# Three norms and one set of operand splits of a hybrid decoder block: who subtracts, when the root is loaded, what TensorE does while it waits

### Which function is being tuned?

```python
def hybrid_decoder(x, c, ...):                     # x (1, 1024, 1024), float32
    mod = silu(c) @ w_ada + b_ada                  # nine vectors: shift, scale, gate of three layers
    h = modulate(rms_norm(x, g_ffn1), sh1, sc1)
    x = x + 0.5 * gt1 * (silu(h @ w1_a) * (h @ w3_a)) @ w2_a       # first feed-forward layer
    h = modulate(rms_norm(x, g_mix), sh2, sc2)
    x = x + gt2 * hybrid_mixer(h, ...)             # short convolution beside a state-space layer
    h = modulate(rms_norm(x, g_ffn2), sh3, sc3)    # the third norm
    x = x + 0.5 * gt3 * (silu(h @ w1_b) * (h @ w3_b)) @ w2_b       # second feed-forward layer
    return rms_norm(x, g_final)                    # the last norm
```

### What does the change do?

Four things are changed. The low parts of t4 are made by VectorE, right after its sum of block product s1 in the first step, and no more by GpSimd. In the third norm ScalarE loads its root table before the last weight splits and the second copy of rows, and takes the root before it applies the gain to the second half. The 37 products of ones in the third norm are gone. In the last norm ScalarE multiplies the residual by the gain, into a free buffer, and VectorE multiplies by the inverse root in two instructions of 128x512 in place of eight of 128x128.

```diff
-SUM_LOWS_BEHIND = {BLOCK_AT["a11", SUM_F]: "t2", BLOCK_AT["s2", SUM_F]: "t3", BLOCK_AT["s4", SUM_F]: "t4"}
+SUM_LOWS_BEHIND = {BLOCK_AT["a11", SUM_F]: "t2", BLOCK_AT["s2", SUM_F]: "t3"}
...
                     if f == SUM_F and role == "a22":
-                        pe.wait_ge(S["h_sum_ready"], KD + j + 1)
+                        pe.wait_ge(S["t1_t4_ready"], KD // 2 + j + 1)
...
                     if (n, k) == (1, 3):
-                        idle_products(4, 0)
                         turn_rows(S["mix_copied"], 1, out_tok, 5, S["mix_turned"])
-                        idle_products(8, 0)
-                        norm_rows(S["x2_squared"], 6, S["norm_full"], 5)
-                        idle_products(20, 0)
+                        norm_rows(S["x2_squared"], 6, S["norm_full"])
...
             def third_norm():
 
                 copy_rows(AT["w_out", 1, 3], 1, 7, S["mix_copied"])
-                load_root()
                 squares(S["x2_ready"], 0, S["x2_squared"])
                 gained(0)
                 squares(S["x2_ready"], 1, S["x2_squared"])
-                gained(1)
                 act.wait_ge(S["norm_full"], 1)
                 act.activation(last_rstd[:, :], bank(6)[:, 0:P], ACT.Sqrt, bias=eps[:, 0:1], scale=1.0 / D).then_inc(S["norm_root"], 1)
+                gained(1)
...
+            def last_gained(n):
+
+                for m in range(4 * n, 4 * n + 4):
+                    act.wait_ge(S["x3_ready"], m + 1)
+                    act.activation(h2[:, m, HALO:OW], x_own[:, m, HALO:OW], ACT.Copy, scale=vec(COL_GAIN[3], m)).then_inc(S["x2_x3_gained"], 1)
...
                 if (kind, n, k) == ("w_out", 1, 2):
                     copy_rows(AT["w_out", 0, 3], 0, 1, S["mix_copied"])
+                    load_root()
...
                 if (kind, n, k) == ("down2", 1, 4):
                     squares(S["x3_ready"], 0, S["x3_squared"])
                     load_root()
+                    last_gained(0)
...
             act.activation(last_rstd[:, :], bank(2)[:, 0:P], ACT.Sqrt, bias=eps[:, 0:1], scale=1.0 / D).then_inc(S["last_root"], 1)
+            last_gained(1)
...
+            def t4_low(j):
+
+                dve.wait_ge(S["h_sum_split"], SUM_ORDER.index(("t4", j)) + 1)
+                dve.tensor_tensor(h_sums[:, 2 * j + 1, 0:HALF], h_plain[:, 2 * j + 1, 0:HALF], spare_sums[:, j, 0, :].bitcast(F32),
+                                  sub).then_inc(S["t1_t4_ready"], 1)
...
                     up_sums(i, *what)
+                    if what == ("s1", SUM_F):
+                        for j in range(KD // 2):
+                            t4_low(j)
...
-            dve.wait_ge(S["x3_ready"], KD)
-            for m in range(KD):
-                dve.scalar_tensor_tensor(out=own_out[:, m, :], in0=x_own[:, m, HALO:OW], scalar=vec(COL_GAIN[3], m), in1=last_rstd[:, :],
-                                         op0=mul, op1=mul).then_inc(S["finished"], 1)
+            by = last_rstd[:, :].rearrange("p (o n) -> p o n", o=1).to_broadcast([P, 4, P])
+            for half in range(2):
+                m = slice(4 * half, 4 * half + 4)
+                dve.wait_ge(S["x2_x3_gained"], KD + 4 * half + 4)
+                dve.tensor_tensor(own_out[:, m, :], h2[:, m, HALO:OW], by, mul).then_inc(S["finished"], 1)
```

More of the change, by code:

```diff
@@ L596, in block_kernel @@
               "x_squared", "x_summed", "stat_full", "root_done", "diagonal_ready", "rstd_full", "rstd_ready",
-              "x_scaled", "h_split", "h_ready", "h_summed", "h_sum_split", "h_sum_ready", "t1_ready",
+              "x_scaled", "h_split", "h_ready", "h_summed", "h_sum_split", "h_sum_ready", "t1_t4_ready",
               "block_formed", "block_split", "block_ready", "plain_block_ready", "block_used", "p1_copied", "up_summed", "silu_half0", "silu_half1",
@@ L608, in block_kernel @@
               "gate_done", "ssm_out_scaled", "merged_ready", "m_turned", "m_split", "m_ready",
-              "mix_copied", "mix_turned", "x2_ready", "x2_squared", "norm_full", "norm_root", "x2_gained", "x2_scaled",
+              "mix_copied", "mix_turned", "x2_ready", "x2_squared", "norm_full", "norm_root", "x2_x3_gained", "x2_scaled",
               "h3_ready", "h3_split", "h3_low_ready", "silu2_done", "gated2", "g_turned", "g_ready", "g_low_ready",
@@ L754, in _ @@
             for half in range(2):
-                sp.wait_ge(S["finished"], 4 * half + 4)
+                sp.wait_ge(S["finished"], half + 1)
                 sp.dma_start(out[:, 512 * half:512 * half + 512],
@@ L779, in sum_low @@
                 plain, high, low_ = {"t2": (h_plain[:, 2 * j, HALF:T], h_sums[:, 2 * j, 0:HALF], h_sums[:, 2 * j, HALF:T]),
-                                     "t3": (spare[:, j, 1, :], h_sums[:, 2 * j + 1, HALF:T], spare_sums[:, j, 1, :]),
-                                     "t4": (h_plain[:, 2 * j + 1, 0:HALF], spare_sums[:, j, 0, :], h_sums[:, 2 * j + 1, 0:HALF])}[which]
+                                     "t3": (spare[:, j, 1, :], h_sums[:, 2 * j + 1, HALF:T], spare_sums[:, j, 1, :])}[which]
                 pool.wait_ge(S["h_sum_split"], count)
@@ L941, in product @@
                     if f == SUM_F and role == "s1":
-                        pe.wait_ge(S["t1_ready"], j + 1)
+                        pe.wait_ge(S["t1_t4_ready"], j + 1)
                     if f == SUM_F and role == "a22":
-                        pe.wait_ge(S["h_sum_ready"], KD + j + 1)
+                        pe.wait_ge(S["t1_t4_ready"], KD // 2 + j + 1)
                     rows = slice(j * P, (j + 1) * P)
@@ L1384, in last_sum_highs @@
                 for j in range(KD // 2):
-                    act.wait_ge(S["t1_ready"], j + 1)
+                    act.wait_ge(S["t1_t4_ready"], j + 1)
                     sum_high("t4", j)
@@ L1547, in gained @@
                     act.wait_ge(S["x2_ready"], m + 1)
-                    act.activation(h2[:, m, HALO:OW], x_own[:, m, HALO:OW], ACT.Copy, scale=scale[2][:, m:m + 1]).then_inc(S["x2_gained"], 1)
+                    act.activation(h2[:, m, HALO:OW], x_own[:, m, HALO:OW], ACT.Copy, scale=scale[2][:, m:m + 1]).then_inc(S["x2_x3_gained"], 1)
+            def last_gained(n):
+                for m in range(4 * n, 4 * n + 4):
+                    act.wait_ge(S["x3_ready"], m + 1)
+                    act.activation(h2[:, m, HALO:OW], x_own[:, m, HALO:OW], ACT.Copy, scale=vec(COL_GAIN[3], m)).then_inc(S["x2_x3_gained"], 1)
             def squares(ready, n, told):
@@ L1761, in t1_low @@
                 dve.wait_ge(S["h_sum_split"], SUM_ORDER.index(("t1", j)) + 1)
-                dve.tensor_tensor(h_low[:, 2 * j, HALF:T], spare[:, j, 0, :], h_high[:, 2 * j, HALF:T].bitcast(F32), sub).then_inc(S["t1_ready"], 1)
+                dve.tensor_tensor(h_low[:, 2 * j, HALF:T], spare[:, j, 0, :], h_high[:, 2 * j, HALF:T].bitcast(F32), sub).then_inc(S["t1_t4_ready"], 1)
+            def t4_low(j):
+                dve.wait_ge(S["h_sum_split"], SUM_ORDER.index(("t4", j)) + 1)
+                dve.tensor_tensor(h_sums[:, 2 * j + 1, 0:HALF], h_plain[:, 2 * j + 1, 0:HALF], spare_sums[:, j, 0, :].bitcast(F32),
+                                  sub).then_inc(S["t1_t4_ready"], 1)
             def form(role, f):
@@ L2233, in third_norm @@
                     half = h2[:, 4 * n:4 * n + 4, HALO:OW]
-                    dve.wait_ge(S["x2_gained"], 4 * n + 4)
+                    dve.wait_ge(S["x2_x3_gained"], 4 * n + 4)
                     dve.tensor_tensor(half, half, by, mul).then_inc(S["x2_scaled"], 1)
```

### What did one profiled run look like?

The page is one execution under the profiler, slowest core; times in us unless marked ns, Lnnn a source line. Parts: engine busy times, 40 slices in busy tenths (PEclk is TensorE's granted clock), DMA queues, the critical chain, the costliest instruction groups (busy, mean ns, idle before and its releaser), DMA issues.

```text
span 1008.7 us, 11991 instructions; the slowest of 8 cores (1006.4 to 1008.7 us)
## 1 busy us (share of the span) xinstructions
PE 975.0 (97%) x4472; PEld 766.4 (76%) x4472; DVE 725.6 (72%) x960; ACT 393.4 (39%) x612; POOL 297.9 (30%) x216
## 2 busy tenths in 40 slices
PE   4999989999999999999999999999999999999997
PEld 4788778888888888888887888878776434588885
DVE  4999876767667675776664665568883899678995
ACT  5334241322313232141424414347572104478874
POOL 0000583544424445342533524522501410000000
PEclk9999999999999999999999999999999999999999
DMA  9784134344333343433121211233137965969980
GB/s 287 240 251 149 50 94 125 105 143 128 121 112 124 125 125 120 128 118 115 59 67 42 63 32 53 66 122 105 64 132 233 306 249 182 288 227 308 340 290 21
DMA packets 50602, 149.07 MB, mean 148 GB/s; under 512 B 5616, under 2 KB 5744, under 8 KB 50544
## 3 DMA queue, kind: packets, MB, share of 16 engines
q1 hardware_dynamic: 49968, 146.82, 45.9%
q10 hardware_dynamic: 576, 1.48, 0.4%
HBM read 147.76 MB, written 0.52 MB: 147 GB/s over the span
## 4 chain that ended last, share of the span: by engine, by line
PE 79%; DVE 12%; issue 3%; POOL 2%; ACT 2%; DMA 1%; SPq 0%; DVEq 0%; ACTq 0%; POOLq 0%
PE psum L948 33%; PE psum L965 19%; PE psum L822 13%; PE psum L1022 4%; PE psum L856 3%; PE psum L890 2%; DMA x_res<-in_x 1%; DVE states L2155 1%; DVE x_res L1897 1%; POOL h_sums L783 1%; PE psum L830 1%; DVE x_low L1988 1%; POOL block_low L774 1%; PE psum L1094 1%; POOL spare_sums L783 1%
## 5 line engine op out<-in xcount | busy, mean ns | idle before, releaser
L774 POOL TENSOR_TENSOR block_low<-block_raw,block_high 128x512 fp32r<-128x512 f32 x173 | 239.9, 1418 | 401.9 <-DVE block_raw L1780 329.6
L1316 ACT ACTIVATE block_high<-block_raw 128x512 fp32r<-128x512 f32 x189 | 112.6, 625 | 193.3 <-DMA block_raw<-in_blocks 131.6
L1897 DVE SCALAR_TENSOR_TENSOR x_res<-psum,gate,x_res 128x1024 f32<-128x1024 f32 x88 | 112.6, 1282 | 68.2 <-PE psum L965 64.0
L948 PE MATMUL psum<-h_high,block_high 128*128 128x512 f32 x304 | 118.7, 390 | 1.0 <-ACT up_sum L1595 0.9
L948 PE MATMUL psum<-h_high,block_low 128*128 128x512 f32 x304 | 118.5, 390 | 0.0
L948 PE MATMUL psum<-h_low,block_high 128*128 128x512 f32 x304 | 118.3, 389 | 0.0
L965 PE MATMUL psum<-fg_high,block_high 128*128 128x512 f32 x352 | 108.9, 390 | 1.9 <-DVE x_res L1897 1.9
L948 PE MATMUL psum<-h_sums,block_high 128*128 128x512 f32 x304 | 109.6, 391 | 0.0
L965 PE MATMUL psum<-fg_low,block_high 128*128 128x512 f32 x352 | 108.4, 389 | 0.0
L965 PE MATMUL psum<-fg_high,block_low 128*128 128x512 f32 x352 | 108.4, 389 | 0.0
L1742 DVE TENSOR_TENSOR w_low<-raw,w_high 128x1024 fp32r<-128x1024 f32 x81 | 96.0, 1220 | 16.3 <-ACT w_high L1307 15.5
(11 more groups left out here) (304 smaller groups left out, 1612.5 us busy)
## 6 DMA issues: line engine op xcount, KB each, us to landing
raw<-in_stream SPq DMA_DIRECT2D x132, 512.0 KB, 9.5
ada_raw<-in_ada SPq DMA_DIRECT2D x72, 512.0 KB, 3.6
block_raw<-in_blocks SPq DMA_DIRECT2D x132, 256.0 KB, 2.7
x_res<-in_x SPq DMA_DIRECT2D x8, 512.0 KB, 10.6
cond<-in_cond SPq DMA_DIRECT2D x1, 512.0 KB, 16.0
b_rows<-in_b_rows ACTq DMA_DIRECT2D x1, 512.0 KB, 6.2
c_pad<-in_c_pad ACTq DMA_DIRECT2D x1, 512.0 KB, 3.7
out<-own_out SPq DMA_DIRECT2D x2, 256.0 KB, 2.1
```

The lines of the kernel that those rows point to most:

```text
L774: pool.tensor_tensor(block_low[n][:, :], block_raw[n][:, :], block_high[n][:, :].bitcast(F32), ALU.subtract).then_inc(S["block_ready"], 1)
L948: last = pe.matmul(bank(to), w[:, rows], x, start=(role not in GOES_ON and j == 0 and part == 0), stop=(j == KD // 2 - 1 and part == 2), s ...
L1316: act.activation(block_high[n][:, :], block_raw[n][:, :], ACT.Copy).then_inc(S["block_split"], 1)
L1897: dve.scalar_tensor_tensor(out=x_res[:, m, :], in0=banks(4 + 2 * (n % 2)), scalar=gate[0][:, m:m + 1], in1=x_res[:, m, :], op0=mul, op1=ad ...
```

### How fast was the old version?

| | |
|---|---|
| time, median of 3 runs | 1011.31 us |
| the profiled execution's own time | 1010.52 us |
| its span, slowest core | 1008.7 us (1006.4 to 1008.7 over the cores) |
| TensorE busy | 975.0 us (97%) |
| VectorE busy | 725.6 us (72%) |
| ScalarE busy | 393.4 us (39%) |
| GpSimd busy | 297.9 us (30%) |
| granted TensorE clock, mean by core | 0.994 to 0.999 |

### What happened to the run time?

The kernel now needs 0.86% more time.

The changed kernel took 1020.0 us, against 1010.46 us before, both medians of 20 executions. The ratio is 1.0086, with a 95% interval of 1.007 to 1.0101: slower by 0.9%, where 1009.1 us was forecast. The profiled execution took 1019.91 us and its span is 1018.1 us. The first lines are of the page of the profile after, the rest is the view of all cores: span and mean granted clock of TensorE.

The account below looks back on a forecast made before the run. TensorE was taken to bound the kernel (97% busy). Terms 1.0 - 2.9 - 0.9 gave -2.8 us; 0.6 us taken back for its clock made about 1009.1 us, range 1005.8 to 1012.6.

Parts of the forecast that it names:

- The term for the clock: Third norm without products of ones: TensorE idles twice for 1.5 to 3 us, its clock may drop briefly; 0.6 us lost.
- way to the other side: Half-speed clock for several microseconds behind the third norm, plus t4 low parts delaying a block product 4 us: about 1014 us.
- The third norm's chain: Third norm: operand ready about 901.3 us, useful products otherwise begin at 904.14 us; 2.9 us gained, later copy of rows included.
- The low parts of t4: TensorE's gap at 139 us: four VectorE subtractions add 2.7 us, part comes back from shorter instructions; net 1 us lost.
- The last norm: Kernel's end: two 128x512 products of about 0.65 us each replace 2.19 us of eight; 0.9 us gained.

### Why was the prediction wrong?

The main cause of the measured loss is TensorE's granted clock. Without the products of ones TensorE waits 2.90 us ahead of the up products of the second feed-forward layer, and in 15 of the 17 executions that the comparison counts one to three pairs of cores were then set to 0.81 of full speed, from 907 to 908 us to the end. That costs such a core 11.5 us (it ends at 1016.9 against 1005.4 us), and the slowest core sets the time. That the loss is this clock is read from the trace and from the spans of all cores.

That the open wait brings it is borne out by counts on one chip, on which the changed kernel itself wasn't timed. With the wait left open, 4 of 19 counted executions had such a pair (3 of 10 of the changed kernel with only this wait open, 1 of 9 of the kernel before with its 37 products taken out). With the wait filled by 12 products of ones in the changed kernel, or all 37 put back, none of 19 had it, nor any of 25 of the kernel before. With 12 products the kernel was also faster than before, there (1007.78 us, ratio 0.9972) and on another chip (1008.51 us, 0.9967); with all 37 it was not (1009.97 us, 1.0005). But on that other chip the changed kernel itself had no such pair in 10 executions, so the kernel isn't all that it takes.

**The term for the clock: wrong, and the step that failed.** The prediction saw the two idle stretches and took off 0.6 us for a short drop, as a correction to a gain. It measured in two parts. On all cores of the changed kernel the clock went to 0.50, and from the first up product to the first silu they took 8.8 to 10.2 us where 7.16 us was the rule: 1.6 to 3.0 us. And then came 0.81, which it hadn't thought of, with 11.5 us. The prediction's way to the other side named a clock at half speed for several microseconds, with 1014 us as its end; no level that holds for the last 100 us was in it. The profile of the kernel before had a hint: its clock is at 0.9 or more in all 40 slices, and products of ones were what stood in TensorE's stream where the third norm makes it wait.

The Trainium skill, page "TensorE: Matmul & The Clock Gate", Part 1, says that the clock falls to 1.2 GHz when TensorE is idle. The rows agree, with 0.50 behind this wait on all eight cores of the changed kernel, but on only four of eight with nothing else left open. The same part tells of a limit on peak current that sets a whole die to 13/16, 0.81, within about 5 to 20 us of a third core's starting dense products. The level agrees with the rows. Two other things differ: here it took pairs of cores (a whole die is seen too, in one execution of the kernel before of 1149.89 us, with a mean clock of 0.81 to 0.82 on cores 4 to 7), and all eight cores of the profiled execution had run dense products at 1.00 from 200 to 840 us.

**The third norm's chain: right way, sized too large.** A start 2.9 us earlier was forecast, with a copy of rows that comes 0.8 us later said to be in that figure. The stretch from the transposes to the first up product shortened from 9.61 to 6.76 us, 2.85 us, but the transposes themselves start 0.8 us later behind the dense products (they wait 1.53 us; with the old order and no products of ones it is 0.69 us). The net is 2.0 us: the delay of the copy had not been taken off.

**The low parts of t4: wrong side.** A loss of 1 us was forecast for moving them from GpSimd to VectorE; TensorE's wait fell from 2.63 to 2.00 us, a gain of 0.6 us. It was read rightly that the wait ends with VectorE's sum for s3 (at 141.55 us in the changed kernel, where TensorE starts at 141.65). What it had too small is what comes back when GpSimd stops: three formations of weight blocks on VectorE took 1.65, 1.20 and 1.76 us beside GpSimd's work and 0.7 us each without it, 2.6 us together, and a column product 1.72 against 1.27 us; that was booked as "about a microsecond, and so should others" and netted to a loss. Saved are 3.0 us; the four subtractions cost 2.5 us, near the 2.7 us put down.

**The last norm: right.** Two products of 128x512 take 1.29 us in place of 2.19 us, 0.9 us gained as forecast.

Where 0.81 is absent the terms come close: -0.6 - 2.0 - 0.9 and, on the chip where the changed kernel was timed again, +1.9 us for 0.50 (9.09 against 7.16 us in the mean from the first up product to the first silu) make -1.6 us. The changed kernel measured there 1009.78 us with a ratio of 0.9987, 1.3 us less than before. That this is near the forecast 1009.1 us is luck: the terms forecast were +1.0, -2.9, -0.9 and +0.6 us. With the wait filled the sum is -3.4 us (7.26 us to the first silu); 0.9967 is 3.3 us, and 0.9972 on the first chip 2.8 us. With all 37 products back it is -0.7 us, and the ratio of 1.0005 (0.9995 to 1.0015) doesn't bear that out.

What stays open: it takes the kernel and the chip, or a state of the chip, and which chip the 20 executions ran on isn't known. Nor is it settled why 0.81 was frequent in the changed kernel (15 of 17), seldom with only the last wait open (3 of 10) and with only the products taken out (1 of 9): the changed kernel didn't run on the chip of the last two. Nor is 0.81 tied to this one wait. In one execution with the wait filled (1024.21 us) cores 2 and 3 went to 0.81 at about 857 us, and the kernel before has executions in which one pair alone ended 20 us late, at a mean clock of 0.964 to 0.97.

### What carries over to other kernels?

Products that nobody reads can be what holds TensorE's clock. When a chain behind them is shortened, cut them to the length of the wait that is left rather than take them out: here 12 in place of 20 ahead of the up products gave the gain of the shorter chain (2.8 and 3.3 us), and none left 1.3 us of it on one chip and lost 10 us in the first timing. Look at the granted clock of every core and not at the mean, as one pair of cores at 0.81 sets the time of all eight; and time such a change on more than one chip. An engine that leaves a shared stretch may give back more to its neighbour than the work that it hands over costs.

### What did the runs show of the hardware that I had not expected?

- A granted clock of 0.81 that begins 6 to 9 us after TensorE resumes from a wait of 2.9 us (about 5 us after its return to full clock, where it had fallen to 0.50), and lasts to the end, 100 us later. By the mean clocks of all executions it came to both cores of a pair (0 and 1, 2 and 3, 4 and 5, 6 and 7), never to one alone; pieces of 48 products of 512 columns then take 1.126 times as long.
- The clock needn't have gone to 0.50 before: cores 2 and 3 of the kernel with only the last wait open stayed at 1.00 through the wait and were at 0.81 by 908 us.
- 0.81 also began elsewhere: at about 857 us on cores 2 and 3 of one execution with the wait of the third norm filled, 5 us after a return from 0.50.
- The same wait of 2.90 us brings 0.50 on some cores and not on others: with only the last wait open, four of eight cores fell and four didn't.
- The same kernel had 0.81 in 15 of 17 counted executions in one timing and in none of 10 on another chip: medians of 1020.0 and 1009.78 us.
- VectorE instructions of 128x512 float32 took 1.2 to 1.8 us beside GpSimd's subtractions when both operands lay in SBUF, and 0.7 us without them; the sum between them that reads one operand from PSUM took 0.67 us either way.
